# Spreading the projection units of an attention stage over its steps, with a new order of the weight blocks in a four-slot ring

### Which function is being tuned?

```python
mod = jnp.dot(jax.nn.silu(c), w_ada) + b_ada
sh1, sc1, g1, sh2, sc2, g2 = jnp.split(mod[:, None, :], 6, axis=-1)
u = layer_norm(x) * (1 + sc1) + sh1
q, k, v, glu_a, glu_b, gate_a, gate_b = jnp.split(jnp.dot(u, w_in), SPLITS, axis=-1)
attn, k_state, v_state = attend(rope(q), rope(k), v, sinks)        # window of 128, 16 query heads, 4 key heads
glu = glu_a * jax.nn.sigmoid(glu_b)
conv_in = jnp.concatenate([conv_prev, glu], axis=1)
conv = jax.nn.silu(layer_norm(causal_depthwise(conv_in, w_dw, b_dw), cn_gain, cn_bias))
merged = jax.nn.sigmoid(gate_a) * jnp.dot(attn, w_br_attn) + jax.nn.sigmoid(gate_b) * jnp.dot(conv, w_br_conv)
x = layer_norm(ALPHA * x + g1 * jnp.dot(merged, w_out), ln1_gain, ln1_bias)
u2 = layer_norm(x) * (1 + sc2) + sh2
h = jax.nn.silu(jnp.dot(u2, w_ffn_gate)) * jnp.dot(u2, w_ffn_up)
x = layer_norm(ALPHA * x + g2 * jnp.dot(h, w_ffn_down), ln2_gain, ln2_bias)
```

### Which lines change?

The six projection units of each of the query groups 2 and 3 go to steps 0, 1, 3, 4, 6 and 7 of their eight steps, the four of group 1 to steps 0, 2, 4 and 6; the adaLN blocks go to single steps between them and from step 27 on. One adaLN block moves from the attention stage to behind branch 1, and one from behind the GLU stage's blocks to the attention's front. `MIDDLE` has eleven blocks, numbered from 0. In the ring two adaLN blocks follow each projection block (three follow gate 1), the first early adaLN block comes one GLU block later, and the second half of the convolution's state is loaded behind GLU block 5 instead of 3. Steps of the convolution's normalization, the reciprocal and the sample's queries move with it.

```diff
@@ -61,10 +61,10 @@
 CONV_AT = {("glu", i, c): ((4 * i - 8, 4 * i - 7, 4 * i - 6)[c],) if c < 2 else (4 * i - 6, 4 * i - 5) for i in range(2, 8) for c in range(3)}
 LASTV = [("conv", 24), ("v", 0), ("v", 1), ("v", 2), ("conv", 25), ("v", 3), ("v", 4), ("conv", 26), ("v", 5), ("v", 6), ("conv", 27), ("v", 7), ("v", 8), ("v", 9)]
 LASTV += [("conv", g) for g in range(28, NG)]
-EARLY = {("glu", i): (2, i - 2) for i in range(2, 8)}
-EARLY[("v",)] = (2, 6)
+EARLY = {("glu", i): (2, i - 3) for i in range(3, 8)}
+EARLY[("v",)] = (2, 5)
 MIDDLE = [("ada", v, b) for b in range(6) for v in (3, 4)][0:11]
-BEHIND = {3: ("ada", 4, 5), 5: ("ada", 3, 6), 7: ("ada", 4, 6), 9: ("ada", 3, 7), 11: ("ada", 4, 7)}
+BEHIND = {1: MIDDLE[10], 3: ("ada", 4, 5), 5: ("ada", 3, 6), 7: ("ada", 4, 6), 9: ("ada", 3, 7), 11: ("ada", 4, 7)}
 
 
 PRE = [("proj", "q", 1, 0, 0), ("proj", "q", 1, 0, 1)]
@@ -74,27 +74,23 @@
 
     steps = [[] for n in range(NU + 2)]
     for k in range(4):
-        steps[k].append(("proj", "q", 1, 1 + k // 2, k % 2))
+        steps[2 * k].append(("proj", "q", 1, 1 + k // 2, k % 2))
     for i in (1, 2):
         for k in range(6):
-            steps[8 * i + k].append(("proj", "q", i + 1, k // 2, k % 2))
-    for i, at in enumerate(((5, 6, 7), (10, 14, 15), (18, 22, 23))):
-        for k in range(3):
-            steps[at[k]].append(MIDDLE[3 * i + k])
+            steps[8 * i + (0, 1, 3, 4, 6, 7)[k]].append(("proj", "q", i + 1, k // 2, k % 2))
+    for at, item in [(1, ("ada", 2, 7))] + list(zip((3, 10, 13, 18, 21, 27, 29, 32, 33, 34), MIDDLE)):
+        steps[at].append(item)
     for k in range(6):
         steps[25 + k].append(("proj", "gate", 0, k % 3, k // 3))
         steps[31 + k].append(("proj", "gate", 1, k % 3, k // 3))
-    steps[28].append(MIDDLE[9])
-    steps[33].append(MIDDLE[10])
     for q in range(4):
         steps[7 + 8 * q].append(("row", 2, q))
-    steps[4].append(("stat",))
-    steps[2].append(("ada", 2, 7))
+    steps[5].append(("stat",))
     return steps
 
 
 PIECES = pieces()
-CNORM = {n: k for k, n in enumerate([15, 22, 23] + list(range(24, 37)))}
+CNORM = {n: k for k, n in enumerate([14, 19, 22] + list(range(24, 37)))}
 
 
 def gate_order():
@@ -132,9 +128,7 @@
         out.append(key)
         if key in EARLY:
             out.append(("ada", *EARLY[key]))
-    for i in range(3):
-        out += [("q", i + 1)] + ([("ada", 2, 7)] if i == 0 else []) + MIDDLE[3 * i:3 * i + 3]
-    out += [("gate", 0), MIDDLE[9], ("gate", 1), MIDDLE[10]]
+    out += [("ada", 2, 6), ("q", 1), ("ada", 2, 7), MIDDLE[0], ("q", 2), *MIDDLE[1:3], ("q", 3), *MIDDLE[3:5], ("gate", 0), *MIDDLE[5:7], ("gate", 1), *MIDDLE[7:10]]
     for kind, j, *b in gate_order():
         if kind == "gate":
             out.append(("gate", j))
@@ -462,7 +456,7 @@
                     pool.wait_ge(pe_done, ("gate", 15))
                     for k in (4, 5):
                         wo_in[k].up(e.dma_start(out=woR[k][:], in_=wo[k]), "all")
-                if key == ("gate", 2):
+                if key == MIDDLE[7]:
                     pool.wait_ge(pe_done, ("S", 31))
                     cache_in.up(e.dma_start(out=vcb[:], in_=vcd.rearrange("p (s g c) -> p s g c", g=4, c=65)), "all")
                 load(*key)
@@ -476,7 +470,7 @@
                     wt_in.up(e.dma_start(out=ids[:], in_=idsd), "all")
                 if key == ("glu", 2):
                     state_in[0].up(e.dma_start(out=XP[:, 0:16, 0:128], in_=stTd[:, 0:16, :]), "all")
-                if key == ("glu", 3):
+                if key == ("glu", 5):
                     pool.wait_ge(dve_done, ("gf", 1))
                     state_in[1].up(e.dma_start(out=XP[:, 16:32, 0:128], in_=stTd[:, 16:32, :]), "all")
                 if key == ("v",):
@@ -824,6 +818,7 @@
                     group(ps[take(u)][:, 0:256], [(uT[:, 8 + kc, x * 128:(x + 1) * 128], r[:, kc, :]) for kc in range(8)], u)
             release("v")
             early("v")
+            ada_cols(2, 6, ALL)
 
             def scores(n):
 
@@ -1559,6 +1554,7 @@
                                      in_=qT[:, :, 1024:1152].rearrange("p (i a) (t s) -> p a i t s", a=2, s=16)[:, ab, :, :, :]), "qs")
 
             early("v")
+            ada_cols(2, 6)
             biggest(0)
             biggest(1)
             for n in range(NU + 2):
@@ -1568,13 +1564,13 @@
                     norm(n - 1)
                 if n + 2 < NU:
                     biggest(n + 2)
-                if n == 14:
+                if n == 11:
                     dve.wait_ge(act_done, "croot")
                     dve.go(e.reciprocal(out=cr[:], in_=cr[:]))
                 if n in CNORM:
                     cnorm(CNORM[n])
-                if n in (23, 24):
-                    sample_q(n - 23)
+                if n in (25, 26):
+                    sample_q(n - 25)
                 if 1 <= n <= NU and ATT[n - 1][0] == "s":
                     turned_o(n - 1)
 
```

### What did one profiled run look like?

The page is one execution under the profiler, slowest core; times in us unless marked ns, Lnnn a source line. Parts: engine busy times, 40 slices in busy tenths (PEclk is TensorE's granted clock), DMA queues, the critical chain, the costliest instruction groups (busy, mean ns, idle before and its releaser), DMA issues.

```text
span 2081.6 us, 33621 instructions; the slowest of 8 cores (2069.5 to 2081.6 us)
## 1 busy us (share of the span) xinstructions
PE 1956.4 (94%) x13845; PEld 1167.5 (56%) x13892; DVE 797.3 (38%) x1467; ACT 444.6 (21%) x823; POOL 99.4 (5%) x185
## 2 busy tenths in 40 slices
PE   1298999999999999999999999999999999999997
PEld 1255667776566666644566665445666544566543
DVE  3427557778321222368811111331111134211188
ACT  2421223666611111126620000000000000000022
POOL 0001010000000000000000000000000000000000
PEclk9999999999999999999999999999999999999998
DMA  9999667657654845773457875234573324443522
GB/s 209 214 171 174 123 121 156 110 94 137 125 128 82 141 83 94 131 221 131 142 113 156 192 174 110 44 79 81 103 143 62 64 58 81 85 78 62 101 112 111
DMA packets 52214, 249.50 MB, mean 120 GB/s; under 512 B 10584, under 2 KB 20440, under 8 KB 25088
## 3 DMA queue, kind: packets, MB, share of 16 engines
q0 software_dynamic: 29104, 171.58, 46.3%
q1 hardware_dynamic: 22960, 75.77, 11.3%
HBM read 392.60 MB, written 30.88 MB: 203 GB/s over the span
## 4 chain that ended last, share of the span: by engine, by line
PE 84%; DVE 7%; DMA 5%; issue 2%; ACT 2%; SPq 0%; DVEq 0%; ACTq 0%
PE quad L665 62%; PE quad L999 5%; PE quad L766 4%; PE quad L911 4%; DMA xs<-xin 3%; PE quad L778 1%; PE quad L675 1%; DVE tW L1607 1%; DMA gluD<-glS 1%; PE quad L840 1%; DVE XR L1729 1%; DMA XP<-gluD 1%; DVE tmp L1720 1%; PE quad L717 1%; PE quad L867 1%
## 5 line engine op out<-in xcount | busy, mean ns | idle before, releaser
L665 PE MATMUL quad<-mergedT,ring 128*128 128x384 bf16 x4224 | 688.9, 326 | 1.5 <-ACT tA L1273 0.9
L665 PEld LDWEIGHTS quad<-mergedT,ring 128*128 128x128 bf16 x4224 | 412.4, 98 | 274.7 <-issue 2.8
L665 PE MATMUL quad<-ring,hT 128*128 128x512 bf16 x1128 | 247.4, 379 | 1.3
L665 PE MATMUL quad<-uT,ring 128*128 128x384 bf16 (+2 forms) x1488 | 245.0, 327 | 0.9 <-ACT sgt L1150 0.9
L665 PEld LDWEIGHTS quad<-uT,ring 128*128 128x128 bf16 x1488 | 145.5, 98 | 98.4 <-issue 1.3
L665 PEld LDWEIGHTS quad<-ring,hT 128*128 128x128 bf16 x1152 | 112.7, 98 | 135.7
L1686 DVE TENSOR_TENSOR hT<-quad,tA 128x384 bf16<-128x384 f32 x66 | 36.8, 558 | 300.9 <-PE quad L665 294.2
L1686 DVE TENSOR_TENSOR hT<-quad,tB 128x384 bf16<-128x384 f32 x66 | 36.8, 558 | 300.3 <-PE quad L665 300.3
L1273 ACT ACTIVATE tA<-quad 128x384 f32<-128x384 f32 x66 | 32.5, 492 | 552.6 <-PE quad L665 552.6
L766 PE MATMUL quad<-uT,ring 128*128 128x384 bf16 (+1 forms) x576 | 100.8, 334 | 0.0
L1273 ACT ACTIVATE tB<-quad 128x384 f32<-128x384 f32 x66 | 32.5, 492 | 304.7 <-PE quad L665 304.7
(11 more groups left out here) (235 smaller groups left out, 2005.7 us busy)
## 6 DMA issues: line engine op xcount, KB each, us to landing
ring<-w POOLq DMA_DIRECT2D x71, 1024.0 KB, 8.3
ring<-wa POOLq DMA_DIRECT2D x48, 1024.0 KB, 17.6
ring<-wgt POOLq DMA_DIRECT2D x16, 1024.0 KB, 11.7
xs<-xin SPq DMA_DIRECT2D x10, 1024.0 KB, 21.5
XS<-xin SPq DMA_DIRECT2D x9, 1024.0 KB, 4.9
x1D<-XS SPq DMA_DIRECT2D x9, 1024.0 KB, 3.9
XR<-x1D SPq DMA_DIRECT2D x9, 1024.0 KB, 5.7
ring<-wbr POOLq DMA_DIRECT2D x8, 1024.0 KB, 7.8
```

The costliest lines, as they stand in the source:

```text
L665: ins = e.matmul(out, lhsT=lhsT, rhs=rhs, start=(i == 0), stop=(i == len(pairs) - 1))
```

### What were the times without the change?

| | before |
|---|---|
| time, median of 3 runs | 2085.07 us (2082.54 to 2404.27) |
| time of the profiled execution | 2083.23 us |
| its span on the slowest core (2069.5 to 2081.6 over the cores) | 2081.6 us |
| TensorE matmuls busy | 1956.4 us, 94% |
| VectorE busy | 797.3 us, 38% |
| ScalarE busy | 444.6 us, 21% |
| chain that ended last: TensorE, VectorE, DMA | 84%, 7%, 5% |

### What was expected?

The prediction took TensorE to bound the kernel where the change acts. Its terms, -6 - 4 + 9 + 2.5 + 1 = +2.5 us on 2085.07 us, gave about 2087 us, with a range of 2078 to 2095 us.

### Did it help?

Slower: a run takes 1.1% more time than it did.

The changed kernel takes 2107.22 us (median of four runs; before in the same set: 2083.88 us). The ratio is 1.0108, with a 95% interval of 1.0085 to 1.0131: it is 1.1% slower, about 23 us.

What follows compares the result with a forecast made beforehand.

Steps and rivals of the forecast that it cites:

- the late load of gate 2: Ahead of gate 2: its block takes gate 1's slot, so TensorE stands for a whole 1 MB load; 9 us lost.
- 4 us in the GLU stage: GLU stage: the later state and block leave the DMA queues to the convolution's input transfers; 4 us gained.
- 6 us in attention: Attention: projection units fill TensorE's waits for the softmax division; 6 of the 14 idle us gained, as an estimate.
- 2.5 us on the clock: Behind the stall on gate 2: the clock may fall as in the GLU stage; 2.5 us lost.
- MIDDLE[7]: Attention: this block takes gate 0's slot after step 30, is used in step 32, and may cost 1 us more.
- The way to the other side: Whole kernel: attention gives back 10 us, the GLU stage 5, gate 2's stall costs 8 without clock loss; about 2078 us.

### Why was the prediction wrong?

It said 2087 us, from 2078 to 2095; the kernel takes 2107.2 us. It named the largest loss, the late load of gate 2, and had the sign of the whole right, but two gains that it set against it, 4 us in the GLU stage and 6 us in attention, did not come.

**Main cause: gate 2 loaded too late (foreseen, sized too small).** The new ring order puts three adaLN blocks behind gate 1, so that gate 2 takes the slot which gate 1 frees with the last projection of attention, and TensorE needs gate 2 next. The prediction put 9 us on the load and 2.5 us on the clock. Measured in the changed kernel's trace: the three gates and a branch block are issued only at 553 us, TensorE waits 11.2 us for gate 2 on the slowest core, and the lower clock, 1.2 GHz for 5 us behind the stall, costs 2.5 us (288 matmuls in 49.42 us instead of 46.96). On four of the eight cores the wait is 8.3 to 8.6 us, which is what was predicted; the slowest core is of the other four, each of which comes to gate 2 later than its neighbour. With this part alone put into the kernel before, it took 2098.9 us, a ratio of 1.0082 (1.0065 to 1.0100): some 15 to 17 us of the 23. About 4 us of these were lost in attention, ahead of the wait, where the prediction had 1 us.

**The failed step: "the later state and block leave the DMA queues to the transfers that feed the convolution; I take 4 us".** The later state is the second half of the convolution's state, loaded two GLU blocks later. It went the other way, by 7.5 us at the end of the stage on the slowest cores. The convolution's first wait on its input grew from 3.1 to 8.5 us between the two slowest cores, and the one at the stage's end from 1.5 to 4.1 us. The step reckoned that fewer bytes in the queues would let the small transfers through sooner. With only the state's load put back, the changed kernel took 2098.6 us; with only that load moved in the kernel before, it took 2091.2 us, 0.36% (0.20 to 0.52) more. So it is this line that costs; with the order of the early blocks undone as well the changed kernel took 2099.8 us, no less. From 196 to 204 us SyncE's queue, which carries the convolution's input, moved 0.35 MB before, beside the state's small packets, and 0.21 MB after, beside whole weight blocks; with the state's load put back it moved 0.73 MB in the 8 us of the state's packets, against 0.31 MB in the same stretch of the changed kernel. How much of this is the packets' size, and how much the weight blocks being held back behind the state, stays open.

**The other failed step: "6 of the 14 idle us back" in attention.** Of the 14 us, 12.5 lay in the attention stage. TensorE's gaps in the first 32 steps, added up in the order of time, came to 10.1 us before and 7.3 us after: 2.8 us came back, not 6. The large gap of a step without projections stayed: before, TensorE waited 2.46 us for the softmax division at 481 us, and after, 1.79 us at 482 us, in both with VectorE busy for nearly all of the time; the other gaps of 2.0 and 1.3 us went, and one of 1.5 us on ScalarE's exponentials came. In the last steps more was lost than won: 1.5 us for an adaLN block, 1.1 us of issue and twice 1.27 us for ScalarE to empty a bank, 5.2 us together against 1.9 before. TensorE's own work took 1.4 us longer at a granted clock of 0.98 against 0.99. The stage as a whole became 1.9 us longer (193.2 against 191.3 us) on the two slowest cores, and some 6 us by the medians of the eight (186.7 and 192.9 us); the 1.9 us are small because the slowest core before had the longest stage there. About 4 of the 6 us came with the adaLN blocks behind gate 1 alone, put into the kernel before. Whether the spreading by itself gave anything, no run shows.

**Right:** that MIDDLE[7], the first adaLN block behind gate 1, would itself cost about 1 us (1.5 us), and that the clock falls behind a stall.

Step by step on the slowest cores, predicted and measured: attention -5 (the -6, and 1 us for MIDDLE[7]) and +1.9, GLU stage -4 and +7.5, gate 2 +9 and +11.3, clock +2.5 and +2.5. The two wrong signs make most of the miss of 20 us. The way to the other side that the prediction named, 2078 us, rested on larger gains in the same two steps.

The attempts to take the late gates away show one thing more. With one adaLN block moved behind branch 13 the wait on gate 2 was gone, and the kernel took 2115.7 us: it then waited 8.9 us for the convolution's output, whose way through HBM was held up behind the same burst of loads (eight small transfers took 22 us to issue, 9 before; on the four cores on which they took 10 to 12 us the wait was 3.5 us or less), and 7.1 us for the output projection. With three blocks moved behind branches 4, 6 and 8 attention's end was clean, and 7.5 us came up at an adaLN block in the branches. An adaLN block is 0.8 us of TensorE's time and 1 MB in a ring of four; the kernel before had these blocks where TensorE waited for none of them.

### What carries over to other kernels?

In a ring of buffers, write down for every block who frees its slot and when, and compare it with when it is needed: a short piece of work that takes a slot costs what it keeps out. A stall can cover another path that is late as well, so a run without the stall may show nothing but the next one; put the suspected cause alone into the kernel before to get its price. And the bytes in flight alone don't tell how long a small transfer takes: look at what stands in the other queue at that time. Before a stage's gain or loss is read from the slowest core, look at the other seven: here the slowest core before had the longest attention stage of all and hid most of what attention lost.

### What did the runs show of the hardware?

A load of fewer bytes made small transfers slower: with only the state's second half, half a MB, moved out of the stretch, the first wait for the transfers from `gluD` grew from 3.1 us or less on all eight cores to 4.7 to 8.3 us on seven of them.

SyncE takes longer to issue the more GpSimd has issued just ahead. Over the eight cores of each kernel the same eight `conD<-CB` transfers took 6.0 to 6.9 us to issue behind 1 MB of weights, 8.1 to 10.0 us behind 2 MB, 10.4 to 22.1 us behind 3 MB, and 17.0 to 23.1 us behind 4 MB.

How long such a load takes goes with the core's place in its pair of neighbours. Of each pair (0 and 1, 2 and 3, 4 and 5, 6 and 7) the core that needed gate 2 first waited 8.3 to 8.9 us for it and the one that needed it later 10.5 to 11.4 us, in all sixteen pairs of the four kernels with this wait; and behind 3 MB of weights, with one block behind branch 13, the eight issues took 10.4 to 11.7 us on the first core of a pair and 20.2 to 22.1 us on the second. That two neighbours' loads meet in something that they share is a reading of this pattern; no run tests it.
